# Finishing the heads: the order of VectorE's work inside one step

**Trace summary.** One profiled execution on the slowest core, in us unless ns is written; L12 is line 12 of the kernel. 1 busy time (PEld: TensorE's weight loads), 2 busy tenths in 40 slices (PEclk: granted clock), 3 DMA queues, 4 the chain that ended last, 5 costly groups with the idle time before them and its releaser, 6 DMA issues. The chain is left out here.

```text
span 3446.9 us, 66014 instructions
## 1 busy us (share of the span) xinstructions
PE 3233.1 (94%) x29038; PEld 2824.9 (82%) x29038; DVE 1235.3 (36%) x2117; ACT 904.9 (26%) x1667; POOL 562.8 (16%) x443
## 2 busy tenths in 40 slices
PE   8997888899999999899999799999898999999997
PEld 6995447799999999664666699997355999999996
DVE  5885544512121211614454444443333211111114
ACT  4122436411111111201545122221322211111112
POOL 1342112022221222000010111111000222122121
PEclk9998999999999999899999899998798999999998
DMA  2234542011111111031242422231200111111112
GB/s 104 63 80 128 166 135 76 26 53 46 47 46 40 53 38 46 28 94 39 96 145 102 101 50 50 50 58 52 109 0 25 44 43 49 43 47 52 37 50 69
DMA packets 176271, 222.42 MB, mean 65 GB/s; under 512 B 104915, under 2 KB 126164, under 8 KB 175476
## 3 DMA queue, kind: packets, MB, share of 16 engines
q1 hardware_dynamic: 163556, 174.42, 17.5%
q0 software_dynamic: 12432, 43.80, 3.5%
HBM read 180.63 MB, written 37.55 MB: 63 GB/s over the span
## 5 line engine op out<-in xcount | busy, mean ns | idle before, releaser
L2892 PE MATMUL f_out<-f_u_hi,f_weights_hi 128*128 128x352 f32 x2112 | 686.9, 325 | 26.3 <-POOL f_weights_lo L2867 25.4
L2893 PE MATMUL f_out<-f_u_lo,f_weights_hi 128*128 128x352 f32 x2112 | 679.9, 322 | 0.0
L2894 PE MATMUL f_out<-f_u_hi,f_weights_lo 128*128 128x352 f32 x2112 | 679.2, 322 | 0.0
L2867 POOL TENSOR_TENSOR f_weights_lo<-f_weights,f_weights_hi 128x1024 fp32r<-128x1024 f32 (+2 forms) x168 | 323.5, 1926 | 1558.6 <-ACT f_weights_hi L2914 1558.6
L1678 PE MATMUL rf_out<-rf_mixed,rf_weights 128*128 128x352 f32 (+2 forms) x1344 | 411.4, 464 | 17.4 <-DVE rf_mixed L1854 17.4
L2892 PEld LDWEIGHTS f_out<-f_u_hi,f_weights_hi 128*128 128x128 f32 x2112 | 398.2, 189 | 32.2 <-POOL f_weights_lo L2867 27.1
L2893 PEld LDWEIGHTS f_out<-f_u_lo,f_weights_hi 128*128 128x128 f32 x2112 | 399.3, 189 | 0.0
L2894 PEld LDWEIGHTS f_out<-f_u_hi,f_weights_lo 128*128 128x128 f32 x2112 | 398.2, 189 | 0.0
L1678 PEld LDWEIGHTS rf_out<-rf_mixed,rf_weights 128*128 128x128 f32 (+2 forms) x1344 | 245.4, 185 | 178.4 <-issue 48.1
L2975 DVE TENSOR_TENSOR f_product<-f_out,f_gate 128x352 f32<-128x352 f32 x132 | 69.2, 525 | 860.3 <-PE f_out L2894 857.7
L2892 PE MATMUL f_out<-f_inner_hi,f_weights_hi 128*128 128x352 f32 x1056 | 342.2, 324 | 4.0 <-DVE f_inner_lo L2986 4.0
(11 more groups left out here) (393 smaller groups left out, 4885.4 us busy)
## 6 DMA issues: line engine op xcount, KB each, us to landing
f_weights<-in_w_gu SPq DMA_DIRECT2D x88, 512.0 KB, 3.6
f_weights<-in_w_down SPq DMA_DIRECT2D x48, 256.0 KB, 2.6
rf_weights<-in_w_rkv SPq DMA_DIRECT2D x24, 512.0 KB, 4.5
f_weights<-in_w_down SPq DMA_DIRECT2D x32, 320.0 KB, 2.9
all_hT<-in_cache_k SPq DMA_DIRECT2D x32, 256.0 KB, 4.8
all_hT<-in_cache_k POOLq DMA_DIRECT2D x32, 256.0 KB, 4.3
all_hT<-in_cache_v SPq DMA_DIRECT2D x32, 256.0 KB, 4.1
all_hT<-in_cache_v POOLq DMA_DIRECT2D x32, 256.0 KB, 4.1
```

What stands on the lines that cost most here:

```text
L2867: pool.tensor_tensor(lo[:, s, :w], raw[:, s, :w], hi[:, s, :w].bitcast(F32), ALU.subtract).then_inc(lo_ready, 1)
L2892: pe.matmul(out, hi[:, s, w], x_hi, start=(k == 0), stop=False)
L2893: pe.matmul(out, hi[:, s, w], x_lo, start=False, stop=False)
L2894: last = pe.matmul(out, lo[:, s, w], x_hi, start=False, stop=(k == parts - 1))
```

**Timings so far.**

- time, median of 3 runs: 3451.14 us (3449.41 to 3456.92)
- the profiled execution's own time: 3448.62 us
- its span in the trace: 3446.9 us
- TensorE (PE) busy: 3233.1 us (94%)
- VectorE (DVE) busy: 1235.3 us (36%)
- ScalarE (ACT) busy: 904.9 us (26%)
- mean granted clock of TensorE: 0.964 of full speed
- `finish_heads` in the trace: about 2410 to 2645 us

**Reference program.**

```python
mean = jnp.mean(ys, axis=-1, keepdims=True)
var = jnp.mean(jnp.square(ys - mean), axis=-1, keepdims=True)
yn = ((ys - mean) * lax.rsqrt(var + GN_EPS)).reshape(B, T, D)
yn = yn * p['rwkv_lnx_g'][i].astype(F32) + p['rwkv_lnx_b'][i].astype(F32)
...
out = ((yn + bonus).astype(u.dtype) * g) @ p['rwkv_wo'][i]
...
h = h + mix
```

**Modification.** Inside VectorE's step the centring of the next unit moves from the first place to the place behind the norm and gate. The instructions, their number, their sizes and the program of every other engine stay as they are.

```diff
                 centre(0)
                 for s in range(UNITS_ + LAG):
-                    if s + 1 < UNITS_:
-                        centre(s + 1)
                     if s > LAG:
                         add(s - LAG - 1)
                     if 0 <= s - NORM < UNITS_:
                         norm(s - NORM)
+                    if s + 1 < UNITS_:
+                        centre(s + 1)
                     if s > LAG + 1:
                         norm_.add(dve, s - LAG - 2)
                 add(UNITS_ - 1)
```

**Outcome.** Change in run time: -1.3%.

The changed kernel takes 3406.82 us (median of 4 runs, 3402.53 to 3411.16) against 3450.27 us before (3446.63 to 3456.92). The ratio is 0.987 with a 95% interval of 0.9856 to 0.9884, that is 45 us less (40 to 50 us by the interval) or, by the medians, 43 us.

What follows compares the result with a forecast made beforehand. TensorE carries the time but waits for VectorE in every step. Gains of 28 and 9 us sum to 37 us with the clock up (19 us down); less a little for first steps, 3417 us, range 3409 to 3434 us.

Steps and rivals of the forecast that it cites:

- the chain and the clock: Eight steps before the projections: cutting mean's sum, centring, norm, gate gains 28 us if the clock stays up, otherwise 10 us.
- the projection's term: Eight steps under the projections: each projection's 1.14 us wait for the residual's addition goes, 9 us in all.
- the step's length at the full clock: Before the projections: a step costs what TensorE does in it, 2.9 us, so eight steps take 23.4 us.
- the deduction: First steps of the stage: a little taken off the 37 us gain, since the clock may still move there.
- no wait for the roots: Norm ahead of centring: no wait for ScalarE's roots expected, as they are taken a step or more before needed.
- way to the other side: Norm waits for ScalarE's roots, delaying centring 1.25 us in all 24 units: 30 us lost, 19 saved, about 3462 us; not expected.

**Why the prediction was right in its mechanism and wrong in its size.**

The prediction was 3417 us with a range of 3409 to 3434 us, a gain of 34 us; the changed kernel took 3406.82 us, a gain of 43 us by the medians.

**What made the kernel faster.** VectorE does its work in the order of its program, and before the change every step of it began with the centring, which waits for a mean's sum that TensorE does only in its next step. Norm, gate and the residual's addition, whose inputs were ready, stood behind that wait, and TensorE needed their results in the same step. Two waits of TensorE came of it: that of the gate's product for a gated unit, in eight steps before the projections, and that of a projection for the addition, in eight steps under them. With norm and gate alone put ahead of the centring the kernel took 3417.7 us for 3450.26; with the residual's addition alone put ahead, 3438.12 us. The first, 33 us, is the main cause: the eight steps before the projections went from 51.9 to 22.1 us.

**Right: the chain and the clock.** The prediction said that mean's sum, centring, norm and gate form one chain per step, that the change cuts it, and that TensorE, no longer pausing, keeps its clock up, for 28 us in the eight steps before the projections. The trace shows 29.8 us. The granted clock in these steps had dropped to 0.50, the 1.2 GHz level, after two steps with pauses of 1.85 and 1.84 us; after the change it is 1.00, the 2.4 GHz level, throughout. That the pausing caused it is shown by a run that left VectorE's order as it was and put products nobody needs into the pauses, of which 0.65 us each stayed: the clock stayed at 1.00 and the eight steps took 38.9 us, the kernel 3435.66 us. So of the 29.8 us, 13 are the clock's fall and 16.8 the wait for the norm at the full clock. The Trainium skill, "TensorE: Matmul & The Clock Gate", in "A second HAM failure mode: psum-queue depth-cycling", tells of a kernel in which short, frequent pauses of TensorE between groups of matmuls made its clock move between the two levels; this trace agrees: with pauses of 1.85 and 1.84 us the clock fell, and with pauses of 1.25 us it stayed low for the rest of the eight steps.

**Wrong: the size of the projection's term.** Under the projections, the prediction took eight waits for the residual's addition of 1.14 us each, 9 us, from the idle time in the rows. That term measured 12 to 13 us: moving the addition alone gained 12 us by the medians, and the trace shows 11.4 us from unit 16 to 23 and 1.3 us behind. The idle time in a row counts from the modelled end of the product before. Without a wait the next product starts before that end: after the change a projection starts 2468.39 - 2467.69 = 0.70 us behind the start of the mean's sum, before it was 2504.68 - 2502.68 = 2.00 us, so a wait costs 1.30 us. The projection behind a wait also took 4.97 us for 4.90, which makes 1.37 us a step and 11 us in all. In one of the eight steps of the trace before, the projection took 6.66 us, 1.7 us more, with a clock of 0.76 around it. The prediction had no term for that. It goes with the wait: the same projection took 6.67 us with norm and gate alone put ahead and 6.66 us with the pauses filled, and both kernels without this wait, the changed one and that with the addition alone put ahead, had 4.90 us and a clock of 1.00 there.

**Wrong: the step's length at the full clock, by a little.** The prediction read 2.9 us from the start of one product to the end of another. From start to start a step is 2.76 us, since the end of a product lies over the start of the next; eight steps make 1.3 us of the 1.8 us by which the 28 us fell short. This is the same error as that of the waits.

**Wrong: the deduction.** The sum of the terms was 37 us, and the prediction took 3 us off for first steps in which the clock might still move. The stretch from the first centring to unit 6 took 12.0 us before and 12.1 us after, with mean clocks of 0.86 and 0.84: nothing was lost there by the change, and the eight steps behind it ran at 1.00. In all, the trace's gain of 43.2 us is 9.2 us more than the predicted 34: 3.7 us in the projection's term (12.7 for 9), 3 us in the deduction, 1.8 us in the eight steps before the projections, and 0.7 us between the two stretches, for which there was no term. That is why the range ended 2 us above the measured time.

**Right: no wait for the roots.** The prediction's way to the other side was a norm that waits for ScalarE's roots and holds up the centring. The norm waited for a root once in the stage, 2.5 us, before and after alike.

**What to carry to other kernels.**

In a pipeline in which each engine walks its steps in program order, list in each engine's step first what has its inputs from an earlier step, and last what waits for the other engine's current step; otherwise that wait is handed on to all that stands behind it. Price a wait by the distance between starts, with and without it, not by the idle time that the row shows. Where pauses of TensorE stand beside a low granted clock, price the pause and the clock together: here the clock added 13 us to 17 us of waiting.

**What was not expected of the hardware.**

The kernel sped up when TensorE was given more to do: 16 products that nobody reads made it 15 us faster by the medians (ratio 0.996, 0.9949 to 0.9972), since in those steps the granted clock stayed at 1.00 where it had been 0.50. The prediction didn't speak of this; the forecast for the run itself was about 3437 us. A pause of 0.65 us was still left in each step. Whether the shorter pause or the fuller step keeps the clock up was not told apart. Nor was it shown why, under the projections, pauses of 1.14 us brought the clock down in one step of eight (0.76 around the projection of 6.66 us) and not in the others.
